# First pass of rows: one row in four goes from TensorE's diagonal products to ScalarE and GpSimd

### Which function is being tuned?

```python
def peer_ffn(h, wq, sub_keys, u, v):
    ...
    def block(start):                      # 128 tokens
        xb = lax.dynamic_slice_in_dim(ht, start, PEER_BLOCK, axis=0)
        ...
        eid = jnp.take_along_axis(cand_id, pos, axis=-1).reshape(PEER_BLOCK, PEER_HEADS * PEER_TOPK)
        g = jax.nn.softmax(top, axis=-1).reshape(PEER_BLOCK, PEER_HEADS * PEER_TOPK).astype(xb.dtype)
        act = jax.nn.gelu(jnp.einsum('td,ted->te', xb, u[eid]))
        return jnp.einsum('te,ted->td', g * act, v[eid])
...
h = h + peer_ffn(rmsnorm(h, peer_norm[l]), peer_wq[l], peer_keys[l], peer_u[l], peer_v[l])
```

### What was edited?

Of the first pass, the second row of every second pair from pair 4 to pair 58 (28 of 128 rows) no longer goes to TensorE. ScalarE multiplies its `v` half by the weight in place, and GpSimd adds it to `X[:, 0, :]` right before it issues the gather that takes the slot over. `added`, `pooled` and `weighed` count the rows of each way. `add_rows` waits for the 28 additions too.

```diff
+POOLED = range(4, 60, 2)
...
+        def on_gpsimd(n):
+            return n < SEL and n % GROUP == 1 and n // GROUP in POOLED
...
+        def pooled(n):
+            return sum(on_gpsimd(m) for m in range(n))
+        def weighed(n):
+            return n - added(n) - pooled(n)
...
# GpSimd, ahead of each gather
-                    if n >= RING and on_vector(n - RING):
+                    if n >= RING and on_gpsimd(n - RING):
+                        k = pooled(n - RING + 1)
+                        po.wait_ge(S_("row_scaled"), k)
+                        po.tensor_tensor(X[:, 0, :], rows[slot][:, D:2 * D], X[:, 0, :], ALU.add).then_inc(S_("row_pooled"), 1)
+                        po.wait_ge(S_("row_pooled"), k)
+                    elif n >= RING and on_vector(n - RING):
                         po.wait_ge(S_("row_added"), added(n - RING + 1))
                     elif n >= RING:
-                        po.wait_ge(rows_done, n - RING + 1 - added(n - RING + 1))
+                        po.wait_ge(rows_done, weighed(n - RING + 1))
...
# TensorE, weigh
-                    if on_vector(n):
+                    if on_vector(n) or on_gpsimd(n):
                         continue
-                    m = n - added(n)
+                    m = weighed(n)
...
# ScalarE, row_weights
+                    if on_gpsimd(n):
+                        v_half = rows[slot][:, D:2 * D]
+                        act.activation(v_half, v_half, ACT.Copy, scale=p_w[:, j:j + 1]).then_inc(S_("row_scaled"), 1)
-                    if on_vector(n):
+                    if on_vector(n) or on_gpsimd(n):
                         continue
...
# VectorE, add_rows
-                v.wait_ge(rows_done, (c + 1) * SEL - added((c + 1) * SEL))
+                v.wait_ge(rows_done, weighed((c + 1) * SEL))
+                v.wait_ge(S_("row_pooled"), len(POOLED))
```

More of the change, by code:

```diff
@@ L1658, in row_weights @@
                 for j in range(g * GROUP, (g + 1) * GROUP):
-                    n = row_of(c, j)[0]
-                    if on_vector(n):
+                    n, slot, turn = row_of(c, j)
+                    if on_gpsimd(n):
+                        v_half = rows[slot][:, D:2 * D]
+                        act.activation(v_half, v_half, ACT.Copy, scale=p_w[:, j:j + 1]).then_inc(S_("row_scaled"), 1)
+                    if on_vector(n) or on_gpsimd(n):
                         continue
-                    m = n - added(n)
+                    m = weighed(n)
                     if m >= DIAGS:
```

### What did one profiled run look like?

The page is one execution under the profiler, slowest core; times in us unless marked ns, Lnnn a source line. Parts: engine busy times, 40 slices in busy tenths (PEclk is TensorE's granted clock), DMA queues, the critical chain, the costliest instruction groups (busy, mean ns, idle before and its releaser), DMA issues.

```text
span 2286.9 us, 25135 instructions
## 1 busy us (share of the span) xinstructions
PE 2019.2 (88%) x8380; PEld 1273.9 (56%) x8380; DVE 1526.0 (67%) x3805; ACT 776.2 (34%) x1779; POOL 946.6 (41%) x692
## 2 busy tenths in 40 slices
PE   8999999999998999997879898879999988787776
PEld 4855589889786555442346554634665545233322
DVE  5787523143236688996767776869787687887755
ACT  2323244444142333333333332223424232333332
POOL 2721378757331334344433233243323333454552
PEclk9999999999999999999989998999999999999999
DMA  8666466666435999999999999999999999999996
GB/s 338 214 205 222 166 194 194 195 202 198 136 131 198 422 416 423 423 391 423 423 418 404 388 412 421 418 423 396 421 416 363 419 421 376 412 425 424 425 424 278
DMA packets 139761, 777.34 MB, mean 340 GB/s; under 512 B 15512, under 2 KB 17688, under 8 KB 73072
## 3 DMA queue, kind: packets, MB, share of 16 engines
q0 software_dynamic: 79248, 559.83, 59.7%
q1 hardware_dynamic: 58160, 213.76, 25.9%
q10 hardware_dynamic: 2224, 2.15, 0.3%
HBM read 774.62 MB, written 1.06 MB: 339 GB/s over the span
## 4 chain that ended last, share of the span: by engine, by line
PE 50%; DMA 23%; DVE 20%; ACT 4%; issue 2%; POOL 0%; SPq 0%; DVEq 0%; ACTq 0%; POOLq 0%
PE banks L841 17%; PE banks L952 14%; DMA rows_b<-in_uv,p_eid 8%; PE banks L989 7%; DMA rows_c<-in_uv,p_eid 7%; DMA arena<-in_uv,p_eid 4%; DVE rows_b L2561 3%; DMA W<-in_weights 3%; PE banks L1214 3%; PE banks L1043 2%; DVE arena L2561 2%; DVE arena L2074 2%; DVE rows_c L2561 2%; ACT arena L1656 2%; DMA arena<-bias_scratch 2%
## 5 line engine op out<-in xcount | busy, mean ns | idle before, releaser
L952 PE MATMUL banks<-rows_b,arena 128*128 128x512 f32 x824 | 394.1, 618 | 82.4 <-ACT arena L1665 82.3
L788 POOL DMA_INDIRECT rows_b<-in_uv,p_eid x228 | 265.8, 1166 | 430.9 <-PE banks L952 376.5
L720 POOL TENSOR_TENSOR W_lo<-W,W_hi 128x1024 fp32r<-128x1024 f32 x135 | 329.6, 2457 | 204.3 <-ACT W_hi L1603 123.3
L952 PE MATMUL banks<-arena 128*128 128x512 f32 x612 | 306.1, 639 | 83.1 <-ACT arena L1665 83.1
L788 POOL DMA_INDIRECT arena<-in_uv,p_eid x171 | 195.3, 1142 | 361.2 <-PE banks L952 295.5
L1654 ACT ACTIVATE arena<-arena 128x2 f32<-128x2 f32 x256 | 52.0, 203 | 835.2 <-DVE arena L2080 834.5
L952 PEld LDWEIGHTS banks<-rows_b,arena 128*128 128x128 f32 x824 | 154.9, 195 | 281.7 <-issue 165.2
L952 PEld LDWEIGHTS banks<-arena 128*128 128x128 f32 x612 | 119.2, 203 | 240.6 <-issue 135.5
L1603 ACT ACTIVATE W_hi<-W 128x1024 fp32r<-128x1024 f32 x152 | 159.6, 1058 | 255.2 <-PE banks L841 158.4
L952 PE MATMUL banks<-rows_c,arena 128*128 128x512 f32 x404 | 197.7, 623 | 39.6 <-ACT arena L1665 39.5
L788 POOL DMA_INDIRECT rows_c<-in_uv,p_eid x113 | 133.6, 1182 | 193.8 <-PE banks L952 164.3
(11 more groups left out here) (335 smaller groups left out, 3331.4 us busy)
## 6 DMA issues: line engine op xcount, KB each, us to landing
W<-in_weights SPq DMA_DIRECT2D x384, 512.0 KB, 7.2
sum_in<-in_sums POOLq DMA_DIRECT2D x24, 512.0 KB, 6.2
rows_b<-in_uv,p_eid POOLq DMA_INDIRECT x228, 14.2
gain<-in_rows SPq DMA_DIRECT2D x7, 512.0 KB, 12.4
gain<-in_rows POOLq DMA_DIRECT2D x6, 512.0 KB, 6.1
arena<-in_keys SPq DMA_DIRECT2D x3, 1024.0 KB, 10.1
arena<-in_uv,p_eid POOLq DMA_INDIRECT x171, 14.4
arena<-in_rows POOLq DMA_DIRECT2D x1, 2048.0 KB, 15.7
```

The costliest lines, as they stand in the source:

```text
L720: po.tensor_tensor(W_lo[:, slot, :], W[:, (PARTS * n + part) % RAW_RING, :], W_hi[:, slot, :].bitcast(F32), ALU.subtract).then_inc(S_("lo_ ...
L788: po.indirect_dma_start(rows[slot], None, io[f"uv{l}"], bass.IndirectOffsetOnAxis(ap=p_eid[:, t, j:j + 1], axis=0))\
L952: mm = pe.matmul(banks[:, plan.bank(f"p_v{c}", b), :], diag[:, m % DIAGS, :], rows[slot][:, D + b * BLK:D + (b + 1) * BLK], start=j == 0, ...
```

### How long did it take before?

| what | value |
|---|---|
| time, median of 3 runs (range) | 2283.21 us (2282.12 to 2288.78) |
| the profiled execution: time, span | 2288.76 us, 2286.9 us |
| TensorE matmul, share of the span | 2019.2 us, 88% |
| VectorE | 1526.0 us, 67% |
| GpSimd | 946.6 us, 41% |
| ScalarE | 776.2 us, 34% |
| gathers (queue q0), whole span | 559.83 MB |
| ScalarE, one 128x1024 copy (L1603) | 1058 ns |
| ScalarE, one 128x128 diagonal (L1665) | 395 ns |

### Faster or slower?

Run time went up by 0.6%.

The changed kernel takes 2298.74 us (median of 6 runs, 2295.45 to 2300.59), the kernel before 2284.28 us in its 6 runs: a ratio of 1.006, 95% interval 1.005 to 1.007.

What follows compares the result with a forecast made beforehand. The prediction took the first pass to be bound by the gathers: 2283 us, less 3 us regained where TensorE was full, plus 2 us of VectorE's delays, gave 2282 us, range 2272 to 2294.

Steps and rivals of the forecast that it cites:

- the first pass is bound by the gathers: First pass, usual slice: DMA share 1.02 at 423 GB/s, about 2.5 us per 1 MB row, VectorE needing 1.22 us.
- most of 3.3 us come back from two slices in which TensorE was full: First pass, two slices at 375 and 378 GB/s against 423 lose 3.3 us; lightening TensorE by 68 us should recover most.
- GpSimd keeps up, with 7.1 us of work per 9.9 us: First pass: GpSimd needs 7.1 us for four rows including one 2.44 us addition, under the 9.9 us they take to land.
- ScalarE's scaling: First pass: ScalarE, a third busy, was to pay 1.06 in place of 0.40 us a row.
- VectorE loses 2 x 0.56 us per addition, 31 us in all: First pass: two VectorE operations slowed beside each of GpSimd's 28 additions, 28 x 2 x 0.56 = 31 us.
- The 1.79 us: Time the prediction took for a VectorE operation of 1024 elements beside GpSimd's subtractions.
- the 1.22 us: Time the prediction took for a VectorE operation of 1024 elements without GpSimd's subtractions beside it.
- earlier in the pass idle time and the ring hide VectorE's loss: Early first pass: VectorE's idle time and the ring, whose being full makes GpSimd wait before gathers, hide the 31 us.
- perhaps 2 us show: Late first pass, VectorE busy 13 to 14.3 of 15 us: 2 us of its 31 us lengthen the kernel.
- The prediction's own way to the slower side, 2293 us: DMA queue empties after each picking of experts, a third of 31 us shows; slower by over 0.3% had chance 0.28.

### Why was the prediction wrong: an addition costs VectorE two microseconds, and it had none to spare?

The main cause: while GpSimd adds a row, VectorE's operations with two operands in SBUF (and some casts) stand until the addition is over; 27 of the 28 additions held one. That took 1.94 us of VectorE for each of 28 additions (busy time 1526.0 to 1580.2 us), in a pass where VectorE, which picks experts beside the rows, had little idle time. With VectorE busy 193.4 of 200 us, slots come free late, the gathers fall from 414 to 377 GB/s between 860 and 1060 us, and the pass ends 14.6 us later. It is shown by a swap: with zero fills of 2.77 us in place of each addition of 2.37 us, at the same place in GpSimd's order, the time was that of the kernel before (ratio 1.0002, 0.9992 to 1.0011). The fills read nothing and add nothing; no run tells the addition's reading from the rest of its work.

The Trainium skill (SBUF — State Buffer, SBUF: two separate sides, and Who interferes with whom) states that a VectorE instruction with two SBUF inputs contends with a GpSimd instruction that reads SBUF and not with one that only writes it, and that whichever starts first keeps the shared ports for its whole instruction while the other is fully blocked. The trace agrees on who is held and for how long: a 128x512 product of 0.68 us took 3.23 us beside an addition and 0.68 us beside a fill. It does not show the order of starting: the record of that product begins 0.30 us ahead of the addition's.

Point by point, 2282 us (range 2272 to 2294) was predicted and 2298.74 measured:

- That the first pass is bound by the gathers: right for the kernel before, on the whole: between 860 and 1060 us the DMA engines' share was 1.01 and VectorE waited 24 us of 200 for rows to land. It stopped being true once VectorE was full.
- That most of 3.3 us come back from two slices in which TensorE was full: not found. With the 28 rows off TensorE and no addition at all, the time was unchanged (ratio 0.9996, 0.9986 to 1.0005). The chain of the kernel before does go over TensorE there, from 996 to 1022 us, but VectorE was nearly as full in the same slices (14.34 and 13.75 of 15 us). With TensorE lighter the chain went over VectorE, and the gathers still dipped, to 380 GB/s; what makes them dip there is not shown.
- That GpSimd keeps up, with 7.1 us of work per 9.9 us: right. With the longer fills it was busier still, and nothing was lost. ScalarE's scaling took 1.13 us a row, not 1.06, and cost no time either: it stayed in the run without additions.
- That VectorE loses 2 x 0.56 us per addition, 31 us in all: the mechanism was right, the size not: 54 us. The 1.79 us that it rested on was the mean of four operations, of which one was held and three were not, and the 1.22 us set against it was of another form; the same form takes 1.28 us undisturbed. The tile view of `X` in the kernel before had the spread, minimum, median and maximum in ns:

```profile
L2080 DVE SCALAR_TENSOR_TENSOR H<-X,st,gain x12: 752/1283/3307, 524.8 to 2282.6; 128x1024 f32<-128x1024 f32 x8, 128x512 f32<-128x512 f32 x4
```

  The held one took 3.31 us, 2.02 above the median. A hold-up is a wait until the other's end, so its size is what is left of the other's duration, whatever the length of the held operation: as a rule one operation held for most of an addition, not two for 0.56 us each.
- That earlier in the pass idle time and the ring hide VectorE's loss, and late in it "perhaps 2 us show": this is the step that failed, the term of the sum that was mis-sized; 14.5 us showed. The loss was never set against VectorE's idle time. From 860 to 1060 us that was 200 - 169.95 = 30 us, and the changed kernel made 17 of its additions there: by the mean, an estimate, 17 x 1.94 = 33 us of holds. There was nothing left to hide them in.
- The prediction's own way to the slower side, 2293 us, took VectorE's delays and the additions ahead of gathers together and let a third of the 31 us show. VectorE's delays were the cause, with too small a hold; the place ahead of the gathers cost nothing, as the fills showed. Of the 54 us 14.5 showed, about a quarter.

That idle time is what decides is shown by the same additions elsewhere. With the 28 additions in the fourth pass instead, the kernel took 2302.53 us, 16.8 more than before (ratio 1.0069, 1.0052 to 1.0085), lost in the slices where VectorE picks experts; with only 12 of them, behind that pass's last picking, VectorE was held up by 24 us and no time was lost (ratio 0.9998, 0.9989 to 1.0008).

TensorE's granted clock, which has the levels 1.2 and 2.4 GHz, also falls, from a mean of 0.98 of full speed to 0.91 between 860 and 1060 us. With the zero fills it is 0.91 there too, and that run is as fast as the kernel before, so the clock explains none of the loss.

### What carries over to other kernels?

An addition moved to GpSimd is not free for VectorE: charge VectorE with most of its duration (here 1.94 of 2.37 us) when VectorE runs operations with two operands in SBUF beside it, and compare that with what VectorE would need to do it itself (here 1.28 us; with VectorE adding the same 28 rows the kernel took 2291.11 us, 5.4 more than before, and not 14.5 more). Then set that sum against VectorE's idle time in the slices where the work lands, not against the mean of the pass: 30 us of idle time did not take 33 us of holds, and in the fourth pass a mean of 72 to 76% busy hid slices that were full.

### What did the runs show of the hardware?

A hold-up is booked as busy time of the held operation, not as a wait: VectorE's busy time rose by 54 us with the same 3805 instructions, and the waits view names no one for it. The sign to look for is a small operation with a large duration, such as 2.17 us for two elements a partition, which took 0.16 us in the kernel before.

A GpSimd fill did not hold two-operand operations, but it held VectorE's casts and the integer operations with one operand on 128x32: with the zero fills in place of the additions the means rose from 195 to 870 ns for a 128x64 cast and from 288 to 816 ns for a bit shift. The additions held the cast too (575 ns); no bit shift ran beside one. The Trainium skill (SBUF — State Buffer, Who interferes with whom) states that `cast` and `tensor_scalar` can enter a mode that uses the ports shared with GpSimd; the durations under the fills agree with that.
